# Order of head 0's value and gate pieces and of the loads of x at the start of a two-layer trunk

### What does this kernel compute?

```python
def retention_mixer(x, positions, w_in, w_out, gn_gain):
    proj = x @ w_in
    q, k, v, g = jnp.split(
        proj, [RET_QK_WIDTH, 2 * RET_QK_WIDTH, 2 * RET_QK_WIDTH + RET_V_WIDTH], axis=-1)
    q = rope(q.reshape(B, S, RET_HEADS, RET_DK), positions)
    k = rope(k.reshape(B, S, RET_HEADS, RET_DK), positions) * (RET_DK ** -0.5)
    v = v.reshape(B, S, RET_HEADS, RET_DV)
    ...
    return (jax.nn.silu(g) * o.astype(x.dtype)) @ w_out

for i in range(DEPTH):
    mix = retention_mixer(...) if i % 2 == 0 else swa_mixer(...)
    x = layer_norm(DEEPNORM_ALPHA * x + mix, ln_gain[i, 0], ln_bias[i, 0])
    x = layer_norm(DEEPNORM_ALPHA * x + hier_moe(x, ...), ln_gain[i, 1], ln_bias[i, 1])
```

### What does the change do?

The eight value and gate pieces of head 0 are loaded, split and multiplied in turns (value 0, gate 0, value 1, gate 1, ...), so that each quarter of x feeds two pieces. Value 0 is still unsplit and comes in two halves; piece 1, now gate 0, comes in one transfer and is split by halves; the later pieces are whole. Quarter 1 of x is issued once quarter 0 has landed, and quarters 2 and 3 once piece 1's high part has been issued. Quarter 0 of x is split first and quarter 3 inside the loop, at p = 3. The values are copied out at p = 7, ahead of the rotary tables, instead of at p = 4.

```diff
@@ -96,7 +96,6 @@
 PIECE = UNIT // 2
 HEAD_PIECES = 12
 HALF = PIECE // 2
-HEAD_0 = (1, 2, 0)
 IN_PIECES = HR * HEAD_PIECES
 PIECES = IN_PIECES + HR * DV // P
 SWA_IN_PIECES = 10
@@ -270,7 +269,7 @@
         first_high = sem("first_high")
         first_low = sem("first_low")
         xT_in = [sem(f"xT_in{i}") for i in range(len(X_LOADS))]
-        first_piece_in = [sem(f"first_piece_in{i}") for i in range(4)]
+        first_piece_in = [sem(f"first_piece_in{i}") for i in range(5)]
         x_in = sem("x_in")
         decay_in = sem("decay_in")
         params_in = sem("params_in")
@@ -442,29 +441,31 @@
                 return rounds
 
 
-            first = d["w_ret_in"][HEAD_0[0]]
-            for i in range(3):
-                cols = slice(i * HALF, (i + 1) * HALF)
-                sp.dma_start(ring_low[:, 0, cols], first[:, cols]).then_inc(first_piece_in[i], 16)
-            sp.dma_start(ring_low[:, 0, 3 * HALF:], first[:, 3 * HALF:UNIT]).then_inc(loaded[0][0], 16)
-            sp.dma_start(ring_low[:, 1, 0:PIECE], first[:, UNIT:UNIT + PIECE]).then_inc(first_piece_in[3], 16)
-            sp.dma_start(ring_low[:, 1, PIECE:], first[:, UNIT + PIECE:]).then_inc(loaded[0][1], 16)
-
-            for u in range(2, RET_UNITS):
+            value, gate, query_key = (d["w_ret_in"][m] for m in (1, 2, 0))
+            for k in range(2):
+                cols = slice(k * HALF, (k + 1) * HALF)
+                sp.dma_start(ring_low[:, 0, cols], value[:, cols]).then_inc(first_piece_in[k], 16)
+            for u in range(4):
+                cols = slice(u * PIECE, (u + 1) * PIECE)
+                if u > 0:
+                    sp.dma_start(ring_low[:, u, 0:PIECE], value[:, cols]).then_inc(first_piece_in[1 + u], 16)
+                sp.dma_start(ring_low[:, u, PIECE:], gate[:, cols]).then_inc(loaded[0][u], 16)
+                if u == 2:
+                    sp.dma_start(pos_i[:, 0:S], d["pos_row"].to_broadcast([P, S])).then_inc(trig_in, 16)
+                    sp.dma_start(pos_i[:, S:S + TT], d["pos_col"]).then_inc(trig_in, 16)
+                    sp.dma_start(cst[:, 0:C_IDENT], d["consts"][:, 0:C_IDENT]).then_inc(trig_in, 16)
+
+            for u in range(4, RET_UNITS):
                 if u >= RET_RING:
                     ret_unit_used(u - RET_RING)
                 m, cols = u // 2, slice(u % 2 * UNIT, (u % 2 + 1) * UNIT)
-                if m < len(HEAD_0):
-                    src = d["w_ret_in"][HEAD_0[m]]
+                if m == 2:
+                    src = query_key
                 elif m < 3 * HR:
                     src = d["w_ret_in"][m]
                 else:
                     src = d["w_ret_out"][m - 3 * HR]
                 load(0, u % RET_RING, src[:, cols])
-                if u == 2:
-                    sp.dma_start(pos_i[:, 0:S], d["pos_row"].to_broadcast([P, S])).then_inc(trig_in, 16)
-                    sp.dma_start(pos_i[:, S:S + TT], d["pos_col"]).then_inc(trig_in, 16)
-                    sp.dma_start(cst[:, 0:C_IDENT], d["consts"][:, 0:C_IDENT]).then_inc(trig_in, 16)
                 if u == 4:
                     sp.dma_start(cst[:, C_IDENT:], d["consts"][:, C_IDENT:]).then_inc(consts_in, 16)
 
@@ -519,10 +520,6 @@
                 pe.wait_ge(w_low, p)
                 return piece_of(p, k)
 
-            def in_piece(h, kind, i):
-                return HEAD_PIECES * h + 4 * (HEAD_0.index(kind) if h == 0 else kind) + i
-
-
             def project_qk(h):
                 for j in range(2):
                     if h == 1:
@@ -530,7 +527,7 @@
                     else:
                         pe.wait_ge(vg_done, 4 * max(h - 1, 0) + 2 + j)
                     for half in range(2):
-                        w = piece(in_piece(h, 0, 2 * j + half), KT)
+                        w = piece(HEAD_PIECES * h + (0 if h else 8) + 2 * j + half, KT)
                         for k in range(KT):
                             for n, (a, b) in enumerate(SPLIT_PRODUCTS):
                                 last = mm(ps[:, j, half * S:(half + 1) * S], w[:, b, k, :],
@@ -541,41 +538,38 @@
             def vg_bank(h, j, t):
                 return 6 if (h, j, t) == (0, 2, 1) else (2 * j + t) % 3
 
-            def project_first_v():
-
-                for i in range(4):
+            def project_first_vg():
+
+                for p in range(8):
+                    i, j = p // 2, 1 + p % 2
+                    if p > 1:
+                        w = piece(p, 2)
                     for k in range(2):
-                        if i == 0:
+                        if p == 0:
                             if k == 0:
                                 pe.wait_ge(xT_in[0], 16)
                             pe.wait_ge(first_piece_in[k], 16)
-                        elif i < 3 and k == 0:
-                            pe.wait_ge(x_split_low, i)
-                            pe.wait_ge(first_low, i)
-                        elif k == 0:
-                            pe.wait_ge(x_split_low, i)
-                            pe.wait_ge(w_low, i)
-                        else:
-                            pe.wait_ge(w_low, i)
+                        elif p == 1:
+                            w = piece_of(p, 2)
+                            pe.wait_ge(w_low if k else first_low, 1)
+                        if k == 0 and p > 0:
+                            pe.wait_ge(x_split_low, i + 1)
                         for t in range(TT):
-                            rows, bank = slice(t * P, (t + 1) * P), ps[:, vg_bank(0, 1, t), :]
-                            if i == 0:
+                            rows, bank = slice(t * P, (t + 1) * P), ps[:, vg_bank(0, j, t), :]
+                            if p == 0:
                                 last = mm(bank, x_staged[:, k, rows], ring_low[:, 0, k * HALF:(k + 1) * HALF],
                                           start=(k == 0), stop=False)
                                 continue
-                            w = piece_of(i, 2)
                             for n, (a, b) in enumerate(SPLIT_PRODUCTS):
                                 last = mm(bank, xT_parts[:, a, 2 * i + k, rows], w[:, b, k, :],
-                                          start=False, stop=(i == 3 and k == 1 and n == 2))
+                                          start=(i == 0 and k == 0 and n == 0),
+                                          stop=(i == 3 and k == 1 and n == 2))
                     last.then_inc(w_used, 1)
 
             def project_vg(h, j):
 
                 def bank_free(t):
-                    if h == 0:
-                        if t == 0:
-                            pe.wait_ge(x_split_low, X_QUARTERS)
-                    elif j == 1 and t == 0:
+                    if j == 1 and t == 0:
                         pe.wait_ge(vg_done, 4 * h)
                     elif j == 1:
                         pe.wait_ge(rope_read, 2 * h + 1)
@@ -585,7 +579,7 @@
                         pe.wait_ge(vg_done, 4 * h + 1)
 
                 for i in range(4):
-                    w = piece(in_piece(h, j, i), 2)
+                    w = piece(HEAD_PIECES * h + 4 * j + i, 2)
                     for t in range(TT):
                         if i == 0:
                             bank_free(t)
@@ -1064,8 +1058,7 @@
             for _ in range(KEEP_BUSY):
                 last = mm(ps[:, 7, 0:2 * P], ones, tri_ones[:, :], start=True, stop=True)
             last.then_inc(busy_done, 1)
-            project_first_v()
-            project_vg(0, 2)
+            project_first_vg()
             project_qk(0)
             for h in range(1, HR):
                 project_qk(h)
@@ -1104,7 +1097,10 @@
             def split_high(p):
 
                 u = p // 2
-                act.wait_ge(loaded[0][u % RET_RING], 16 * (u // RET_RING + 1))
+                if p < 8 and p % 2 == 0:
+                    act.wait_ge(first_piece_in[1 + u], 16)
+                else:
+                    act.wait_ge(loaded[0][u % RET_RING], 16 * (u // RET_RING + 1))
                 if p >= SPLIT_BUFS:
                     act.wait_ge(w_used, p - SPLIT_BUFS + 1)
                 af(w_parts[:, p % SPLIT_BUFS, 0, :], ring_low[:, u % RET_RING, p % 2 * PIECE:(p % 2 + 1) * PIECE],
@@ -1113,7 +1109,7 @@
 
             def copy_out(h, j, t):
 
-                act.wait_ge(w_used, HEAD_PIECES * h + 4 * (j + 1 if h > 0 else j))
+                act.wait_ge(w_used, HEAD_PIECES * h + 4 * (j + 1) if h > 0 else 6 + j)
                 if h >= 2 and t == 0:
                     if j == 1:
                         act.wait_ge(ret_o, 2 * (h - 1))
@@ -1143,44 +1139,47 @@
                 act.wait_ge(xT_in[min(i, len(X_LOADS) - 1)], 16)
                 af(xT_parts[:, 0, ks, :], x_staged[:, ks, :], ACT.Copy).then_inc(x_split_high, 1)
 
-            def split_first_high(p, half):
+            def split_first_high(half):
 
                 cols = slice(half * HALF, (half + 1) * HALF)
-                if p == 2:
-                    act.wait_ge(first_piece_in[3], 16)
-                elif half == 0:
```

(58 more changed lines are left out.)

### What did one profiled run look like?

How to read it: one execution, slowest core, us unless ns; L and a number is a source line. 1 busy time by engine, 2 the same in 40 slices (tenths; PEclk the granted TensorE clock), 3 DMA queues, 4 the chain that set the end, 5 groups by cost and what they waited for, 6 DMA issues and landing times.

```text
span 566.4 us, 7341 instructions
## 1 busy us (share of the span) xinstructions
PE 541.1 (96%) x2827; PEld 357.7 (63%) x2827; DVE 286.3 (51%) x498; ACT 196.1 (35%) x331; POOL 48.7 (9%) x55
## 2 busy tenths in 40 slices
PE   7999999999999998999999997999999999999991
PEld 4899789799777887545433435976687545433430
DVE  2677767648638567322221128699767322222127
ACT  3563343444435445212111114357634212111112
POOL 0300000000000001070000044000001070000001
PEclk9999999999999998999999999899998999999997
DMA  8999544545435573599999999991350599999921
GB/s 292 407 414 399 181 138 164 184 148 159 164 124 190 181 277 141 203 393 425 421 426 422 426 422 237 277 374 58 117 181 1 190 393 425 421 426 424 426 118 74
DMA packets 23171, 153.53 MB, mean 271 GB/s; under 512 B 2960, under 2 KB 3248, under 8 KB 5216
## 3 DMA queue, kind: packets, MB, share of 16 engines
q1 hardware_dynamic: 21520, 145.10, 67.5%
q0 software_dynamic: 1040, 6.26, 2.9%
q10 hardware_dynamic: 576, 1.70, 1.0%
HBM read 152.00 MB, written 1.05 MB: 270 GB/s over the span
## 4 chain that ended last, share of the span: by engine, by line
PE 87%; DVE 6%; ACT 2%; issue 2%; DMA 1%; DVEq 0%; SPq 0%; ACTq 0%
PE ps L751 20%; PE ps L594 14%; PE ps L773 10%; PE ps L536 8%; PE ps L822 5%; PE ps L921 5%; PE ps L784 5%; PE ps L660 4%; PE ps L671 3%; PE ps L1005 2%; PE ps L568 2%; DMA ring_low<-in_w_ret_in 1%; PE ps L721 1%; PE ps L761 1%; DVE z L1786 1%
## 5 line engine op out<-in xcount | busy, mean ns | idle before, releaser
L1381 DVE TENSOR_TENSOR ret_parts<-ring_low,ret_parts 128x1024 fp32r<-128x1024 f32 x61 | 74.6, 1224 | 64.7 <-ACT ret_parts L1110 64.5
L751 PE MATMUL ps<-ring_low,moe_work 128*64 128x512 f32 x400 | 100.2, 594 | 0.0
L1110 ACT ACTIVATE ret_parts<-ring_low 128x1024 fp32r<-128x1024 f32 x61 | 64.6, 1059 | 95.6 <-PE ps L594 50.6
L594 PE MATMUL ps<-ret_parts 128*128 128x512 f32 x336 | 78.8, 394 | 0.0
L594 PEld LDWEIGHTS ps<-ret_parts 128*128 128x128 f32 x336 | 62.9, 188 | 14.0 <-issue 1.0
L751 PEld LDWEIGHTS ps<-ring_low,moe_work 128*64 128x64 f32 x400 | 31.1, 137 | 54.0 <-issue 53.3
L1268 ACT ACTIVATE moe_parts<-ps 128x512 fp32r<-128x512 f32 x32 | 19.1, 597 | 122.1 <-PE ps L773 122.1
L1758 DVE TENSOR_TENSOR moe_parts<-ps,moe_parts 128x512 fp32r<-128x512 f32 x32 | 22.1, 692 | 75.5 <-ACT moe_parts L1268 75.5
L536 PE MATMUL ps<-ret_parts 128*128 128x256 f32 x384 | 46.7, 283 | 0.0
L536 PEld LDWEIGHTS ps<-ret_parts 128*128 128x128 f32 x384 | 46.3, 192 | 0.1
L773 PE MATMUL ps<-ring_low,moe_work 128*64 128x512 f32 x176 | 43.8, 598 | 0.0
(11 more groups left out here) (218 smaller groups left out, 635.6 us busy)
## 6 DMA issues: line engine op xcount, KB each, us to landing
ring_low<-in_w_moe_in SPq DMA_DIRECT2D x50, 1024.0 KB, 10.3
ring_low<-in_w_ret_in SPq DMA_DIRECT2D x22, 1024.0 KB, 11.6
ring_low<-in_w_moe_out SPq DMA_DIRECT2D x22, 1024.0 KB, 11.4
ring_high<-in_w_moe_in SPq DMA_DIRECT2D x14, 1024.0 KB, 10.5
ring_high<-in_w_moe_out SPq DMA_DIRECT2D x10, 1024.0 KB, 9.4
ring_low<-in_w_ret_out SPq DMA_DIRECT2D x8, 1024.0 KB, 4.9
ln_rows<-in_ln_rows POOLq DMA_DIRECT2D x4, 1024.0 KB, 12.5
ring_low<-in_w_swa_in SPq DMA_DIRECT2D x3, 1024.0 KB, 16.6
```

Source lines behind the costliest of these rows:

```text
L594: last = mm(ps[:, vg_bank(h, j, t), :], xT_parts[:, a, 2 * i + k, t * P:(t + 1) * P], w[:, b, k, :], start=(i == 0 and k == 0 and n == 0), ...
L751: last = mm(ps[e * SLOTS:(e + 1) * SLOTS, 4 + i % 2, :], xsT[:, half * KT // 2 + k, (2 * i + e) * SLOTS:(2 * i + e + 1) * SLOTS], w[e][:, ...
L1110: af(w_parts[:, p % SPLIT_BUFS, 0, :], ring_low[:, u % RET_RING, p % 2 * PIECE:(p % 2 + 1) * PIECE], ACT.Copy).then_inc(w_high, 1)
L1381: tt(w_parts[:, b, 1, :], ring_low[:, u % RET_RING, p % 2 * PIECE:(p % 2 + 1) * PIECE], w_parts[:, b, 0, :].bitcast(F32), ALU.subtract).th ...
```

### How fast was the old version?

| | us |
|---|---|
| median of 3 runs (lowest, highest) | 566.22 (565.7, 566.32) |
| the profiled execution, its own time | 568.29 |
| its span in the profile | 566.4 |
| TensorE matmul busy | 541.1 (96% of the span) |
| VectorE busy | 286.3 (51%) |
| ScalarE busy | 196.1 (35%) |

### What was expected?

The prediction took TensorE as the bound through head 0, waiting only at the very start, so savings there should reach the end. Terms -1.6 - 0.9 + 0.5 = -2.0 us gave 564.2 us, range 562.6 to 566.3.

### Faster or slower?

New time over old: 1.0031, so close to no change.

| | before | after |
|---|---|---|
| median of 22 executions, us | 566.38 | 568.39 |
| lowest to highest, us | 565.45 to 568.89 | 566.12 to 570.79 |
| profiled execution: time, span, us | 568.29, 566.4 | 569.16, 567.3 |

The ratio after to before is 1.0031, with a 95% interval of 1.0018 to 1.0044: the change makes the kernel slower, by about 1.8 us (1.0 to 2.5).

The account below looks back on a forecast made before the run.

Parts of the forecast that it names:

- an earlier start: Start of head 0: with less of x competing, split matmuls begin at about 10.0 us instead of 11.6, -1.6 us.
- half a gain in clock: Value matmuls at the start: idle stretch shrinks to about 1 us; a clock that holds gives -1.7 us, half counted, -0.9.
- a late landing of the last 512 KB of x: Load issued near 9.8 us lands near 16.5, splits end near 19.3, TensorE wants them at 18.4: +0.5 us on average.
- worst case: The last 512 KB of x also take 9.2 us, land at 19.0 us and are split by 21.9 us.
- Each quarter feeds 24 matmuls, 5.5 us, so the splits keep up: Head 0's start: each quarter of x feeds 5.5 us of matmuls against 3.2 us of VectorE's splits.
- way to slower: Last 512 KB of x land at 19.0 us; new idle stretch brings 1.7 us of low clock: about 568 us; slower 0.10.
- The gate piece was put at 8.6 us: Start of head 0: the gate piece lands at 8.6 us; its first half is then split in 0.63 and 0.70 us.
- the split matmuls were put at 10.0 us: TensorE at the start of head 0: matmuls start at about 10.0 us instead of 11.6, -1.6 us.

### Why was the prediction wrong?

The forecast was 564.2 us, 2 us faster, as the sum of three terms: an earlier start (-1.6 us), half a gain in clock (-0.9) and a late landing of the last 512 KB of x (+0.5). The change measured 0.31% slower (0.18 to 0.44%). The first term was right and the other two failed, and the term that decided, the wait for the second quarter of x, was put at nothing.

**The main cause.** Quarter 1 of x, the second of its four 256 KB quarters, is wanted as soon as the 12 matmuls of the first gate piece are done, at 12.5 to 12.7 us, and wanted there already split. The change issues it only at 5.7 to 6.0 us, when quarter 0 has landed, and it then takes 6.2 to 6.9 us: it lands at 11.9 to 12.8 us in three traces. Its two splits and those of the second value piece follow, so TensorE stood idle for 3.0, 2.9 and 2.3 us, and ran at the lower granted clock (0.50) for about 3 us close behind it in all three traces, which cost another 1.7 to 1.9 us. With quarter 1 issued at the start and all else of the change kept, the traced execution had neither, its 84 split matmuls took 19.56 us in one piece, and the ratio to the kernel before fell from 1.0031 (1.0018 to 1.0044) to 1.0012 (0.9999 to 1.0024). With only the late issue of x added to the kernel before, and no turns, it was 1.16% slower, with 4.0 us of idle time and the low clock behind it.

**A part of it that was not tried: the order of the splits.** Most of the idle stretch is not transfer but splitting: in the first trace quarter 1 landed at 12.80 us, 0.1 us after the 12 matmuls were done, and the other 2.9 us are its own split and then that of the second value piece (1.05 us on ScalarE, 1.24 us on VectorE). That piece had landed at 9.5 us (9.3 to 9.5 in the three traces), and ScalarE stood idle for 3.40 us in between, because its program has quarter 1 first. With the value piece split first, what is left behind the landing is quarter 1's own 0.63 and 0.69 us: an estimate from these rows is a start at about 14.2 us instead of 15.7, an idle stretch of 1.5 us instead of 3.0. Whether the low clock would then stay away, and whether that would make up for the loss, no run shows.

**The step that failed: only the last 512 KB of x were priced as late.** The prediction had the 512 KB issued near 9.8 us take 6.7 us in its sum, 9.2 in its worst case, and let quarter 1, issued 4 us sooner into the same busy engines, be there in time. "Each quarter feeds 24 matmuls, 5.5 us, so the splits keep up" holds for a quarter that has landed, and not for quarter 0: its first piece goes unsplit, so only 12 split matmuls, 3.0 us, stand between the early start and the wish for quarter 1. In the kernel before, a 768 KB load that took 9.2 us was the warning. The term for the last 512 KB, +0.5 us, cost nothing: they were issued at 8.3 us and landed 6.7 us later, at 15.0 us, before TensorE, late anyway, had used up quarter 1. That the 6.7 us agree with the prediction's is luck: it says that it scaled 9.2 us by size, and that gives 6.1. So is the nearness of the measured 568.39 us to the 568 that the prediction gave as its way to slower: that way led over the last 512 KB, not over quarter 1.

**The second step that failed: low clock taken for a property of the kernel before.** The prediction read 1.8 us of low clock in the one trace of the kernel before and gave half of it, 0.9 us, as likely gain. In two more traces of that kernel the granted clock stays at 1.00 there, its 36 value matmuls take 8.42 and 8.40 us instead of 10.02, and the queries begin at 30.63 and 30.83 us instead of 32.5. There was mostly nothing to gain. A hint stood in the figures of before: its profiled execution took 568.29 us, the median 566.22. In the kernel before TensorE stood idle for 2.11 us behind the first piece in the trace with the low clock, and for 1.24 and 1.75 us in the two without; the changed kernel's stretches of 2.3 to 3.0 us brought it three times of three, and one of 1.8 us, with SyncE's later loads held back, did so too. The Trainium skill, TensorE: Matmul & The Clock Gate, section What's actually happening, says that the throttled state is the default and activity lifts it; the traces agree, as in their first 35 us the low clock came each time with an idle stretch, from 1.8 us of it up, and ended while TensorE was busy.

**What was right.** The gate piece was put at 8.6 us and landed by 8.28; the split matmuls were put at 10.0 us and started at 9.68. Against 11.33 and 11.54 us in the two traces of the kernel before without low clock that is 1.7 to 1.9 us earlier, as forecast (1.6).

**The sum again,** from the traces with queries at 33.77 us (changed) and 30.63 us (before): start 9.68 instead of 11.33, -1.65; idle stretch +3.01; low clock 18.06 - 72 x 0.227 = +1.72; the small losses over 0.227 us a matmul, of the changed kernel less those of the kernel before, +0.07. That is +3.1 us, and the spans, 567.3 and 564.3 us, differ by 3.0. From the queries to the end the spans are the same within 0.7 us (533.3 to 534.0 us in the six traces of the two kernels), so all of the loss arises in the first 34 us and no later stage gives it back. The medians of all executions differ by only 2.0 us: the executions that were not traced hold less of it, and which part varies there is open.

**Why the turns bring nothing even when quarter 1 is early.** Once the kernel before starts its split matmuls at 11.3 to 11.5 us, TensorE does not wait again before the queries, so turns have no wait to take away; only an earlier start pays. With quarters 0 and 1 at the start, the gate piece landed at 9.79 us and the matmuls started at 11.22 us, no more than 0.3 us ahead. With all of x at the start, the gate piece, now one transfer of 512 KB, landed at 10.91 us and they started at 12.34 us, 0.8 to 1.0 us later than before: that kernel was 0.23% slower. The early start of the changed kernel is paid with the late quarter: the more of x was issued ahead of it, the later the gate piece landed, at 8.3, 9.8 and 10.9 us. The Trainium skill, DMA: Bandwidth & Descriptors, section Issuing engines are not separate DMA queues, says that transfers of all issuing engines run on the same 16 DMA engines and interleave; the traces agree, as those three landings on SyncE's queue moved with what ScalarE's had been given.

**What stays open.** The order of the splits, as said. How the engines share their time between the two queues: with SyncE's later loads held until quarter 1 was there, it landed at 11.60 us, 0.3 to 1.2 us earlier, the idle stretch was 1.8 us and the kernel 0.19% slower than before; what makes up the remaining 5.7 us was not tried. In that trace the last weights issued ahead of quarter 1 landed at 11.4 us, just before it. The first gate piece in two halves with all of x at the start was not tried either.

### What carries over to other kernels?

When an order lets one load go first, price the load that goes second from the moment it is issued, with a latency from the profile under the same traffic, and compare its landing plus its splits with the first instruction that wants it: that is one subtraction for each deferred load, the small and early one too. Where an engine takes its work in program order, see that what has landed is not split behind what has not. Idle stretches of 2.3 to 3.0 us on TensorE cost another 1.7 to 1.9 us in clock here. And before low clock in one trace is counted as something to win, compare that execution's time with the median of the unprofiled ones; a trace 2 us above it holds 2 us that the median has not.

### What did the runs show of the hardware?

A 256 KB load issued at 5.7 to 6.0 us, behind some 3 MB issued on another queue, took 6.2 to 6.9 us, hardly less than the 512 KB load issued at 8.28 us (6.7 us). One kernel, unchanged, had 3 us at a granted clock of 0.50 behind its first idle stretch in one trace and none in two others, a difference of 1.6 us in 36 matmuls. By length of the idle stretch, over all ten traces: none behind 0.69, 0.94, 1.24 and 1.75 us, low clock behind 1.78, 2.11, 2.3, 2.9, 3.0 and 4.0 us. It began between 0.3 us before and 1.4 us after the end of the stretch; that the length alone decides is not shown.
